# The last expert pair's gate and up products placed ahead of the down products of the pair before it

### What does this kernel compute?

```python
def expert_block(args):
    xblk, e = args
    hid = jax.nn.silu(xblk @ w_gate[e]) * (xblk @ w_up[e])    # 1024 -> 512
    return hid @ w_down[e]                                    # 512 -> 1024
...
y = jax.ops.segment_sum(yb * row_w[:, None].astype(yb.dtype), row_tok, num_segments=t + 1)[:t]
...
return rms_norm_2(h, final_g)
```

### What was edited?

The pairs 0 to 14 are gone through as before, but the down products of pair 14 are no longer done in their turn. TensorE now does the gate and up products of pair 15 first, then the down products of pair 14, the transposes of the hidden values of pair 15, the scatter of pair 14, and the down products of pair 15. The 8 loads of the last gates and ups come ahead of the 4 loads of the down products of pair 14; the data in memory is laid out in that order, and the loads are issued by the same loop. ScalarE and VectorE follow the new order. The work of each step is the same, cut into functions.

```diff
+GATES_AT = {p: PER_PAIR * p for p in range(PAIRS - 1)}
+GATES_AT[PAIRS - 1] = PER_PAIR * (PAIRS - 2) + 8
+DOWN_AT = {p: PER_PAIR * p + 8 for p in range(PAIRS - 2)}
+DOWN_AT.update({PAIRS - 2: LOADS - 8, PAIRS - 1: LOADS - 4})
...
 # ScalarE
+                for p in range(PAIRS - 1):
+                    gate_tanh(r, p)
+                    gathered_lower(r, p + 1)
+                    hidden_turned(r, p)
+                    if p < PAIRS - 2:
+                        weighed_high(r, p)
+                gate_tanh(r, PAIRS - 1)
+                weighed_high(r, PAIRS - 2)
+                hidden_turned(r, PAIRS - 1)
+                weighed_high(r, PAIRS - 1)
...
 # VectorE
+                    if p < PAIRS - 2:
+                        weighed_low(r, p)
+                scatter_matrix(r, PAIRS - 1)
+                hidden(r, PAIRS - 1)
+                weighed_low(r, PAIRS - 2)
+                scatter_turned(r, PAIRS - 1)
+                weighed_low(r, PAIRS - 1)
...
 # TensorE
+            def gates_and_ups(r, p):
+                pe.wait_ge(xg_low, total(r, PAIRS, p + 1))
+                if p or r is not None:
+                    pe.wait_ge(hT_ready, total(r, PAIRS, p))
+                    pe.wait_ge(scwT_ready, total(r, PAIRS, p))
...
+                    w = double(r, GATES_AT[p] + k)
...
+            def downs(r, p):
+                pe.wait_ge(hT_ready, total(r, PAIRS, p + 1))
...
+                    w = double(r, DOWN_AT[p] + f)
...
+                for p in range(PAIRS - 1):
+                    gates_and_ups(r, p)
                     if p:
                         pe.wait_ge(yg_low, total(r, 2 * PAIRS, 2 * p))
+                    pe.wait_ge(g_ready, total(r, PAIRS, p + 2))
+                    gather()
+                    hidden_turned(r, p)
                     if p:
                         scatter(0)
                         scatter(1)
+                    scatter_turned(r, p)
+                    if p < PAIRS - 2:
                         pe.wait_ge(xg_low, total(r, PAIRS, p + 2))
                         pe.wait_ge(xg_high, total(r, PAIRS, p + 2))
+                        downs(r, p)
+                gates_and_ups(r, PAIRS - 1)
+                downs(r, PAIRS - 2)
+                hidden_turned(r, PAIRS - 1)
+                for c in range(2):
+                    pe.wait_ge(yg_low, total(r, 2 * PAIRS, 2 * PAIRS - 3 + c))
+                    scatter(c)
+                scatter_turned(r, PAIRS - 1)
+                downs(r, PAIRS - 1)
```

More of the change, by code:

```diff
@@ L1018, in gathered_lower, with gate_tanh, hidden_turned @@
                 ins.then_inc(xg_low, 1)
+            def gate_tanh(r, p):
+                act.wait_ge(expert_used, total(r, LOADS, GATES_AT[p] + KT))
+                if p or r is not None:
+                    act.wait_ge(hx_ready, total(r, PAIRS, p))
+                act.activation(gate_th, psum[4][:], ACT.Tanh, scale=0.5).then_inc(hid_th, 1)
+            def hidden_turned(r, p):
+                act.wait_ge(hT_done, total(r, PAIRS, p + 1))
+                act.copy(hT.rearrange("p f c -> p (f c)"), psum[4][:]).then_inc(hT_ready, 1)
@@ L1020, in experts_of_round, with weighed_high @@
+            def weighed_high(r, p):
+                act.wait_ge(scwT_ready, total(r, PAIRS, p + 1))
+                act.wait_ge(down_half, total(r, PAIRS, p + 1))
+                act.mul(ygh[:, 0:512], dbank[0][:], w_slot).then_inc(yg_high, 1)
+                act.wait_ge(expert_used, total(r, LOADS, DOWN_AT[p] + FE // P))
+                act.mul(ygh[:, 512:1024], dbank[1][:], w_slot).then_inc(yg_high, 1)
             def experts_of_round(r):
                 gathered_lower(r, 0)
[L1022 to L1035, removed]
@@ L1833, in gathered_upper, with scatter_matrix, hidden, scatter_turned @@
                     ).then_inc(xg_high, 1)
+            def scatter_matrix(r, p):
+                if p or r is not None:
+                    dve.wait_ge(scwT_ready, total(r, PAIRS, p))
+                for e in range(2):
+                    for tt in range(TT):
+                        column = bass.ds(total(r, NE, 2 * p + e), 1)
+                        ins = ts(scw[:, tt, CAP * e:CAP * e + CAP], slots[:], rank[:, tt, column],
+                                 ALU.is_equal, wall[:, tt, column], ALU.mult)
+                ins.then_inc(scw_ready, 1)
+            def hidden(r, p):
+                dve.wait_ge(hid_th, total(r, PAIRS, p + 1))
+                stt(act_, gate_th, 1.0, psum[4][:], ALU.add, ALU.mult).then_inc(silu_done, 1)
+                dve.wait_ge(silu_done, total(r, PAIRS, p + 1))
+                stt(hx, act_, 0.5, psum[5][:], ALU.mult, ALU.mult).then_inc(hx_ready, 1)
+            def scatter_turned(r, p):
+                dve.wait_ge(scwT_done, total(r, PAIRS, p + 1))
+                dve.tensor_reduce(w_slot, psum[5][:, 0:T], AX.X, ALU.add)
+                ts(scwT[:], psum[5][:, 0:T], 0.0, ALU.not_equal).then_inc(scwT_ready, 1)
+            def weighed_low(r, p):
+                for c in range(2):
+                    dve.wait_ge(yg_high, total(r, 2 * PAIRS, 2 * p + c + 1))
+                    some = slice(c * 512, c * 512 + 512)
+                    stt(ygl[:, some], dbank[c][:], w_slot, ygh[:, some].bitcast(F32), ALU.mult, ALU.subtract
+                        ).then_inc(yg_low, 1)
             def experts_of_round(r):
@@ L1839, in experts_of_round @@
                 gathered_upper(r, 0)
[L1840 to L1865, removed]
+                for p in range(PAIRS - 1):
+                    gather_matrix(total(r, NE, 2 * p + 2))
+                    scatter_matrix(r, p)
+                    hidden(r, p)
+                    gathered_upper(r, p + 1)
+                    scatter_turned(r, p)
[6 more added lines that the diff above has]
+                weighed_low(r, PAIRS - 1)
             dve.wait_ge(rounds_ready, 1)
@@ L2547, in _, with hidden_turned, scatter_turned @@
             half = (slice(0, CAP), slice(CAP, 2 * CAP))
+            def gates_and_ups(r, p):
+                pe.wait_ge(xg_low, total(r, PAIRS, p + 1))
+                if p or r is not None:
+                    pe.wait_ge(hT_ready, total(r, PAIRS, p))
+                    pe.wait_ge(scwT_ready, total(r, PAIRS, p))
+                for k in range(KT):
+                    if k == 4:
+                        pe.wait_ge(xg_high, total(r, PAIRS, p + 1))
+                    w = double(r, GATES_AT[p] + k)
+                    for c in range(2):
+                        for e in range(2):
+                            a = e * UNIT + c * FE
+                            ins = mm(psum[4 + c][half[e]], xg[:, k, half[e]], w[:, a:a + FE], k == 0, k == KT - 1)
+                    ins.then_inc(expert_used, 1)
+            def hidden_turned(r, p):
+                pe.wait_ge(hx_ready, total(r, PAIRS, p + 1))
+                for f in range(FE // P):
+                    ins = pe.transpose(psum[4][:, f * P:f * P + P], hx[:, f * P:f * P + P], ident[:])
+                ins.then_inc(hT_done, 1)
+            def scatter_turned(r, p):
+                pe.wait_ge(scw_ready, total(r, PAIRS, p + 1))
+                for tt in range(TT):
+                    ins = pe.transpose(psum[5][:, tt * P:tt * P + P], scw[:, tt], ident[:])
+                ins.then_inc(scwT_done, 1)
+            def downs(r, p):
+                pe.wait_ge(hT_ready, total(r, PAIRS, p + 1))
+                for f in range(FE // P):
+                    w = double(r, DOWN_AT[p] + f)
+                    for c in range(2):
+                        for e in range(2):
+                            a = e * UNIT + c * 512
+                            ins = mm(dbank[c][half[e]], hT[:, f, half[e]], w[:, a:a + 512], f == 0, f == FE // P - 1)
+                        if f == FE // P - 1 and c == 0:
+                            ins.then_inc(down_half, 1)
+                    ins.then_inc(expert_used, 1)
             def experts_of_round(r):
@@ L2653, in lay_out @@
     experts[:, KT:] = by_pair(a["w_down_2"][0], FE // P)
+    in_order = np.empty((LOADS, P, 2 * UNIT), np.float32)
+    for p in range(PAIRS):
+        in_order[GATES_AT[p]:GATES_AT[p] + KT] = experts[p, :KT].reshape(KT, P, 2 * UNIT)
+        in_order[DOWN_AT[p]:DOWN_AT[p] + FE // P] = experts[p, KT:].reshape(FE // P, P, 2 * UNIT)
     def column(v):
@@ L2680, in lay_out @@
         "stream": stream,
-        "experts": experts.reshape(LOADS, P, 2 * UNIT),
+        "experts": in_order,
         "xT": a["x"][0].T.reshape(KT, P, T).transpose(1, 0, 2),
```

### Where does the old version spend its time?

How to read it: one execution, slowest core, us unless ns; L and a number is a source line. 1 busy time by engine, 2 the same in 40 slices (tenths; PEclk the granted TensorE clock), 3 DMA queues, 4 the chain that set the end, 5 groups by cost and what they waited for, 6 DMA issues and landing times.

```text
span 1148.7 us, 17754 instructions
## 1 busy us (share of the span) xinstructions
PE 1099.5 (96%) x7038; PEld 803.4 (70%) x7038; DVE 648.0 (56%) x1342; ACT 395.6 (34%) x662; POOL 6.0 (1%) x21
## 2 busy tenths in 40 slices
PE   9899999999997999999999999999999999999994
PEld 5878778996897999999789995444444444443442
DVE  4899997726557899988898853222222222221213
ACT  5522326426454565556575321111111111111112
POOL 2000000000000000000000000000000000000000
PEclk9999999999999999999999989999999999999998
DMA  7444323544244666665453489999999999999993
GB/s 290 147 149 145 103 88 111 177 147 146 75 147 129 197 223 224 223 227 196 146 201 111 147 329 420 422 420 421 420 421 420 421 421 421 420 421 421 420 421 155
DMA packets 56550, 302.64 MB, mean 263 GB/s; under 512 B 6545, under 2 KB 7441, under 8 KB 31889
## 3 DMA queue, kind: packets, MB, share of 16 engines
q1 hardware_dynamic: 53712, 290.74, 66.2%
q10 hardware_dynamic: 2752, 10.72, 2.5%
HBM read 300.39 MB, written 1.05 MB: 262 GB/s over the span
## 4 chain that ended last, share of the span: by engine, by line
PE 77%; DMA 10%; DVE 9%; ACT 2%; issue 2%; SPq 0%; ACTq 0%; DVEq 0%
PE psum L1898 76%; DMA arena<-in_experts 5%; DMA sq<-in_experts 2%; DMA spare<-in_experts 2%; DVE arena L1076 2%; DVE arena L1079 2%; DVE w_low L1076 2%; ACT w_high L621 1%; PE psum L2575 0%; DVE x L1076 0%; DMA arena<-in_memT 0%; DVE h_low L1076 0%; DVE rt L1079 0%; DVE arena L1073 0%; ACT arena L857 0%
## 5 line engine op out<-in xcount | busy, mean ns | idle before, releaser
L1898 PE MATMUL psum<-arena 128*64 128x512 f32 (+5 forms) x1448 | 258.4, 450 | 8.8 <-DMA arena<-in_experts 2.6
L1898 PEld LDWEIGHTS psum<-arena 128*64 128x64 f32 (+2 forms) x1448 | 134.1, 161 | 133.9 <-issue 118.3
L1076 DVE TENSOR_TENSOR w_low<-ring,w_high 128x1024 fp32r<-128x1024 f32 x146 | 176.7, 1220 | 26.5 <-ACT w_high L621 26.2
L1898 PE MATMUL psum<-h_high,w_high 128*128 128x256 f32 x528 | 151.8, 288 | 8.3 <-DVE w_low L1076 4.8
L621 ACT CAST w_high<-ring 128x1024 fp32r<-128x1024 f32 x146 | 150.6, 1043 | 25.9 <-DMA ring<-in_stream 20.1
L1898 PE MATMUL psum<-h_low,w_high 128*128 128x256 f32 x528 | 149.0, 282 | 0.0
L1898 PE MATMUL psum<-h_high,w_low 128*128 128x256 f32 x528 | 148.9, 282 | 0.0
L1898 PE MATMUL psum<-y_high,w_high 128*128 128x256 f32 x480 | 137.2, 286 | 6.7 <-DVE y_low L1079 3.9
L1079 DVE SCALAR_TENSOR_TENSOR arena<-arena,psum 128x512 f32<-128x512 f32 (+1 forms) x44 | 29.1, 662 | 196.0 <-ACT arena L1026 188.9
L1898 PE MATMUL psum<-y_low,w_high 128*128 128x256 f32 x480 | 135.6, 282 | 0.0
L1898 PE MATMUL psum<-y_high,w_low 128*128 128x256 f32 x480 | 135.5, 282 | 0.0
(11 more groups left out here) (255 smaller groups left out, 1454.4 us busy)
## 6 DMA issues: line engine op xcount, KB each, us to landing
ring<-in_stream SPq DMA_DIRECT2D x180, 512.0 KB, 3.5
arena<-in_experts SPq DMA_DIRECT2D x88, 1024.0 KB, 26.3
parts<-in_experts SPq DMA_DIRECT2D x27, 1024.0 KB, 26.8
ring<-in_experts SPq DMA_DIRECT2D x27, 1024.0 KB, 26.5
spare<-in_experts SPq DMA_DIRECT2D x16, 1024.0 KB, 26.2
x<-in_experts SPq DMA_DIRECT2D x9, 1024.0 KB, 26.3
sq<-in_experts SPq DMA_DIRECT2D x8, 1024.0 KB, 26.5
h<-in_experts SPq DMA_DIRECT2D x8, 1024.0 KB, 26.4
```

The costliest lines, as they stand in the source:

```text
L1076: return dve.tensor_tensor(o, a, b, op)
L1898: return pe.matmul(o, a, b, start=start, stop=stop, skip_group_check=True)
```

### How long did it take before?

| | |
|---|---|
| time, median of 3 runs | 1153.62 us (1152.66 to 1155.85) |
| the profiled execution's own time | 1150.4 us |
| its span in the trace | 1148.7 us |
| granted TensorE clock, mean of the span | 0.989 of full speed |
| TensorE matmul busy in the span | 1099.5 us (96%) |
| bytes moved by DMA | 302.64 MB, mean 263 GB/s |
| GB/s in the slices 25 to 39 of 40 (28.7 us each) | 420 to 422 |
| GB/s in the slice 40 | 155 |

### What happened to the run time?

Change in run time: -0.27%.

The changed kernel takes 1150.86 us (median of 21 runs, 1148.35 to 1153.88) against 1154.11 us for the kernel before on the same chip (21 runs). The ratio is 0.9973, with a 95% interval of 0.9964 to 0.9983: 3.1 us faster, with 2.0 to 4.2 us inside the interval. The profiled execution took 1153.24 us, with a span of 1151.5 us. That span is longer than the 1148.7 us of the one before, although the kernel is faster: the executions of one kernel spread over 5.5 us, and in the traces most of the difference lies ahead of the changed part (in the three traces of the kernel before, the last load ahead of the gap is used at 1120.96, 1124.77 and 1120.72 us). So the two traces are compared here from a common point, the use of the last load ahead of the gap (the row with a start of 1120.96 us in the earlier trace rows).

The account below looks back on a forecast made before the run. The loads set the pace, so only TensorE's work behind them could shrink: 2.24 us by the gap, limited to 2.0 us by the last load's landing (end at 1132.87 us at the latest). Expected 1151.6 us, range 1149.8 to 1153.6 us.

Parts of the forecast that it names:

- The loads set the pace: Where the change acts: loads at 420 GB/s, 1 MB every 2.49 us, end when they ended before; no issue moves.
- The gap shrinks from 4.92 to 2.68 us: Ahead of the last down products: low half 1.52, half a scatter 0.94, turned scatter matrix 0.22 us; a gain of 2.24 us.
- The landing of the last load: At the end: four loads at 2.49 us, then 1.96 us of products, end at 1132.87 us at the latest; gain 2.0 us.
- The gates of pair 15 start later: Gates of pair 15 wait for the turned scatter matrix; the waits for loads take up the later start.
- one piece after the other: Slower case: both pairs' low parts, copy, transposes and scatter in the gap take about 6.5 instead of 4.92 us, giving 1155.2 us.
- The end comes 2.0 us earlier: End of the last down products, by the last load's bound: a gain of 2.0 us; 1151.6 us expected, range 1149.8 to 1153.6.
- A gain ahead of the experts: Rival in the follow-up: about 1.1 of the 3.1 us come from where the two programs lie differently in memory; no chance given.
- Within 0.3%: Whole kernel time: a change of at most 0.3% (3.5 us) either way, chance 0.86; faster by more 0.11, slower by more 0.03.

Follow-up runs that it names:

- a second comparison: The changed kernel with no edit, run again beside the kernel with the scatter first; ratio 0.9970 (0.9959 to 0.9982) against the kernel before, 3.5 us faster.
- products alone: The changed kernel's new order of products, with loads kept in the order of the kernel before; ratio 1.0038 (1.0022 to 1.0055), 4.4 us slower.

### Why was the prediction right in its cause and short in its size?

The main cause is shown: TensorE stood idle for the SiLU behind the last gate and up products (2.23 us between them and the transposes), and the change puts the down products of the pair before there, whose pace the loads set anyway, so that the SiLU is done when they end. The gap is the time from the end of the products ahead of this chain of work to the start of the last down products. The stretch from the use of the last load ahead of the gap to the end of the last down products went from 13.92 to 12.10 us. Moving only the scatter of pair 14 into that idle time of the old kernel, with loads and expert products in the old order, brought the stretch to 12.52 us and the time to 0.9975 of before (0.9963 to 0.9988). So 1.40 of the 1.82 us come from filling the idle time, and 0.42 us from the new order of loads and products.

**The loads set the pace, and the change moves none of their issues.** Right. The loads moved 421 GB/s after and 420 GB/s before, and they still come one every 2.49 us. (The Trainium skill, DMA: Bandwidth & Descriptors, section "Where 436 GB/s comes from", puts a ceiling of 435 GB/s on the 16 ports into SBUF, which agrees with these numbers.) With the new order of products but the old order of loads the kernel was 4.4 us slower than before (ratio 1.0038), so the order of the loads had to move too.

**The gap shrinks from 4.92 to 2.68 us.** Nearly. It was 3.10 us. The step that was mis-sized is the scatter: the sum took both low halves and then half a scatter (1.52 and 0.94 us). In the trace the scatter starts behind the first low half, 0.75 us behind the down products, and all of it, 2.13 us, then stands in the chain; with the turned scatter matrix (0.22 us) that is 3.10 us.

**The landing of the last load is the other bound, 2.0 us of gain at most by it.** Right as a bound, and close to binding. With the scatter left out of the new gap TensorE waited for the last loads, and the stretch shrank only from 12.10 to 11.90 us. The bound that the prediction worked out from the pace of the loads makes a stretch of 11.91 us.

**The gates of pair 15 start later, and that costs nothing.** Right. TensorE waits 1.05 us for the turned scatter matrix ahead of them, and then still waits for the loads used at 1123.31 and 1125.80 us.

**The kernel gets slower if the work of the two pairs in the gap runs one piece after the other, about 6.5 us.** It did not. TensorE turned the hidden values of pair 15 while the low half of pair 14 was made, and ScalarE copied them during the scatter. The 6.5 us isn't the sum of the pieces named either: low halves 1.52, copy 0.59, transposes 0.63, scatter 1.87 and turned matrix 0.22 us make 4.83 us.

**The end comes 2.0 us earlier, so the time is 1151.6 us.** The time was in its range, but the gain was mis-sized: 2.0 us stood where 3.1 and, in a second comparison, 3.5 us were measured. The stretch, as the first trace of either kernel has it, accounts for 1.82 us of them. That is near the forecast, although the bound that gave the forecast, the loads, did not set it: TensorE's own chain did, with a stretch 0.19 us longer than the loads allow (12.10 against 11.91 us). The prediction took the end of the old kernel from one trace, in which the clock stayed at full speed. In one of three traces of the old kernel it fell to 0.50 behind the idle 2.23 us, and scatter, turned matrix and last products took 1.55 us more, a stretch of 15.47 us. The changed kernel leaves 0.19 us of idle time before the scatter instead, and both its traces show 1.00 and 12.10 us. So by the traces the gain is 1.82 us in some executions and 3.4 us against those in which the old kernel's clock falls.

What stays open is how often that happens, and whether it is all of the rest. One execution in three, as in the traces, would make 2.3 us, which lies inside both intervals (2.0 to 4.2 and 2.1 to 4.7 us), but below both measured gains. Filling the idle time of the old kernel with useless products gave 0.9996 (0.9981 to 1.0012), which allows anything up to the full 1.55 us, and nothing as well. The old kernel with only its scatter moved has the rest too, 2.9 us of gain against 1.40 us of stretch, so it isn't tied to the new order of loads. And the rest shows only beside executions of the old kernel with medians of 1154.11 and 1154.47 us. On a chip where the old kernel took 1152.61 us, four edited kernels showed none: by their stretches against 13.92 us they should take 1.0015 (with the pad), 1.0044 (products alone), 0.9982 and 1.0003 (new and old kernel without the scatter), and 1.0021, 1.0038, 0.9989 and 1.0005 were measured, each of the four sums inside its interval. The changed kernel itself was not run there, so this is a hint that the rest lies with the old kernel's executions, and not shown.

A gain ahead of the experts isn't supported. A pad of 3.57 us in the new gap made the kernel slower than before (1.0021, interval 1.0007 to 1.0035), by as much as its longer stretch explains (1.0015). In the traces the changed kernel was no faster there: a group of 66 products at about 350 us took 10.47 and 10.45 us in its two traces, and 8.07, 10.48 and 8.01 us in the three of the old kernel.

**Within 0.3%.** The 0.27% measured is inside the bound, and the interval reaches beyond it, to 0.36%. The forecast gave a gain of over 0.3% a chance of 0.11; it deserved more.

### What carries over to other kernels?

Where a stream of loads sets the pace, as here, look at the chain of dependent work behind the last loads, and in it for the time in which the engine that does the products stands idle. Work that is ready can be moved into that time: 1.87 us of scatter moved there shortened the end by 1.40 us, and no load had to move. Putting the loads whose results have the longest chain behind them ahead of others, so that the chain runs while the rest land, brought 0.42 us more. Filled idle time may also keep TensorE's clock up: the clock fell there in one of the three traces of the old kernel, and in none of the six of kernels with the time filled, which is too few to call it shown. Taking work out of such a stretch can gain nothing, as the old kernel without its scatter showed (ratio 1.0005).

### What did the runs show of the hardware that wasn't expected?

The granted clock of TensorE fell behind a short idle time, and not each time. The old kernel, with the same idle 2.23 us behind the last gate and up products, ran on at 1.00 in two traces; in a third it was granted 0.50 of full speed, 1.2 instead of 2.4 GHz, from 1131 to 1133 us, and the products of the scatter started every 0.43 us instead of every 0.23 us. With the scatter left out of that kernel the last products took 8.81 instead of 7.04 us, so that the 1.41 us by which the gap had shrunk were lost again. (The Trainium skill, TensorE: Matmul & The Clock Gate, Part 1, says that the gate passes either half or all of the pulses; the rows agree, with 1.00 and 0.50 as the two levels.) A window between them, as the 0.78 from 1129 to 1131 us of the third trace, holds products at both distances.

The same happens ahead of the experts, and is part of the spread of the executions there: from 340 to 365 us the granted clock was 1.00, 0.86 and 1.00 in the three traces of the old kernel, and 0.86 in both of the changed one. The group of 66 products took 8.0 to 8.1 us at the one and 10.5 us at the other.
